# One pool of PSUM banks, one padded wave for the samples' attention, two gate buffers, the sink column on VectorE, and a new order of items in every slot

**Profiler page.** One profiled execution on the slowest core, in us unless ns is written; L12 is line 12 of the kernel. 1 busy time (PEld: TensorE's weight loads), 2 busy tenths in 40 slices (PEclk: granted clock), 3 DMA queues, 4 the chain that ended last, 5 costly groups with the idle time before them and its releaser, 6 DMA issues.

```text
span 3131.1 us, 48078 instructions; the slowest of 8 cores (3097.2 to 3131.1 us)
## 1 busy us (share of the span) xinstructions
PE 2611.2 (83%) x14672; PEld 1248.6 (40%) x14672; DVE 1844.5 (59%) x3305; ACT 1622.9 (52%) x2830; POOL 725.8 (23%) x1324
## 2 busy tenths in 40 slices
PE   4438898689994799986899779997999799978897
PEld 2125454344442354433344334433444344434343
DVE  3434486554875536854378545875488556865592
ACT  3434454654556434555355654556456645555462
POOL 1211164111322214611123111321122112311130
PEclk8768999889997899997999989998999899989899
DMA  7385787569976967855998589976988589867796
GB/s 139 49 126 107 147 143 126 96 150 171 151 123 113 169 116 149 151 95 104 186 169 153 110 182 170 153 130 128 182 158 141 112 178 174 153 121 158 144 154 142
DMA packets 169449, 440.03 MB, mean 141 GB/s; under 512 B 32608, under 2 KB 50800, under 8 KB 168816
## 3 DMA queue, kind: packets, MB, share of 16 engines
q0 software_dynamic: 103904, 335.65, 63.8%
q1 hardware_dynamic: 65296, 101.31, 12.0%
HBM read 734.06 MB, written 46.56 MB: 249 GB/s over the span
## 4 chain that ended last, share of the span: by engine, by line
PE 63%; ACT 11%; DVE 11%; issue 7%; DMA 4%; POOL 3%; SPq 2%; DVEq 0%; ACTq 0%; POOLq 0%
PE ps L592 59%; ACT L878 2%; DMA mbuf<-xp 2%; DVE xc L1317 2%; DVE Pn L1387 1%; DVE h L1221 1%; ACT Sb L1108 1%; PE ps L608 1%; ACT rr L1073 1%; DVE Sb L1372 1%; ACT rr L1064 1%; DVE mm L1297 1%; ACT mm L1079 1%; DVE ii L1310 1%; SPq L1692 1%
## 5 line engine op out<-in xcount | busy, mean ns | idle before, releaser
L592 PE MATMUL ps<-h,wslot 128*128 128x512 bf16 x6272 | 1464.9, 388 | 53.3 <-ACT rr L1064 23.6
L592 PEld LDWEIGHTS ps<-h,wslot 128*128 128x128 bf16 x6272 | 609.1, 100 | 787.6 <-issue 130.1
L1244 DVE SCALAR_TENSOR_TENSOR cvr<-ps,smalls,cvr 128x512 f32<-128x512 f32 x1024 | 699.3, 743 | 156.2 <-ACT cvr L993 155.7
L993 ACT ACTIVATE cvr<-ps,smalls 128x512 f32<-128x512 f32 x512 | 397.2, 780 | 329.2 <-PE ps L592 326.6
L592 PE MATMUL ps<-A,wslot 128*128 128x512 bf16 x2048 | 488.2, 400 | 2.4 <-DVE A L1256 2.4
L592 PEld LDWEIGHTS ps<-A,wslot 128*128 128x128 bf16 x2048 | 207.3, 102 | 265.9 <-issue 56.7
L1460 POOL DMA_DIRECT2D wslot<-wup_r x256 | 139.0, 545 | 584.9 <-PE ps L592 575.0
L890 ACT ACTIVATE sq<-ps 128x512 bf16<-128x512 f32 x128 | 76.2, 595 | 300.4 <-PE ps L592 300.3
L1146 ACT ACTIVATE sgt<-ps 128x512 f32<-128x512 f32 x128 | 76.1, 594 | 208.3 <-PE ps L592 208.2
L1200 DVE TENSOR_TENSOR mbuf<-mbuf,rstd 128x512 f32<-128x512 f32 x128 | 82.3, 684 | 163.6 <-ACT rstd L906 163.6
L1297 DVE SCALAR_TENSOR_TENSOR mm<-rr 128x1024 f32<-128x1024 f32 x32 | 39.2, 1225 | 234.9 <-ACT rr L1073 234.9
(11 more groups left out here) (158 smaller groups left out, 2932.9 us busy)
## 6 DMA issues: line engine op xcount, KB each, us to landing
wslot<-wup_r POOLq DMA_DIRECT2D x256, 512.0 KB, 8.3
wslot<-win_r POOLq DMA_DIRECT2D x144, 512.0 KB, 9.1
wslot<-wdn_r POOLq DMA_DIRECT2D x128, 512.0 KB, 7.9
xspill<-mbuf SPq DMA_DIRECT2D x96, 256.0 KB, 10.0
xin<-xspill SPq DMA_DIRECT2D x96, 256.0 KB, 8.4
wslot<-wlo_r POOLq DMA_DIRECT2D x32, 512.0 KB, 6.5
wslot<-wao_r POOLq DMA_DIRECT2D x32, 512.0 KB, 6.9
wslot<-wout_r POOLq DMA_DIRECT2D x32, 512.0 KB, 8.1
```

Source lines behind the costliest of these rows:

```text
L592: r = e.matmul(out(t), lhs(k), rhs(k), start=(k == 0), stop=(k == nk - 1))
L993: e.activation(out=cvr[:, r, vg, 0:TP], in_=t[:, :], func=AF.Identity, scale=taps(l, 2, jj), bias=tapb(l, jj)).then_inc(cv_ok.tick(s, j, v ...
L1244: x = e.scalar_tensor_tensor(out=o, in0=t[:, :], scalar=taps(l, k, jj), in1=o, op0=ALU.mult, op1=ALU.add)
```

**Old kernel.**

| | us |
|---|---|
| three runs | 3128.7, 3290.9, 3379.3 (median 3290.9) |
| the profiled execution | 3132.7 |
| its span, slowest core (core 5) | 3131.1 |
| the eight cores' spans | 3097.2 to 3131.1 |
| PE busy | 2611.2 |
| DVE busy | 1844.5 |
| ACT busy | 1622.9 |
| POOL busy | 725.8 |

**Reference program.**

```python
def layer(x):                                  # DEPTH = 2, D_MODEL = 1024
    xr, q, k, v, g = split(rmsnorm(x) @ w_in)
    # branch A: causal conv of width 4, then the RG-LRU
    xc = conv4(xr)
    r, i = sigmoid(xc @ wr + br), sigmoid(xc @ wi + bi)      # 8 diagonal blocks
    a = exp(-8 * r * softplus(-lam))
    h_t = a_t * h_{t-1} + sqrt(1 - a_t**2) * (i_t * xc_t)    # a scan over time
    # branch B: window of 128 keys, 8 query heads on 2 kv heads
    p = exp(q @ k.T / sqrt(128) + bias - m)                  # m: max over keys and the sink
    o = (p / (sum(p) + exp(sink - m))) @ v
    x = x + rmsnorm((sigmoid(gA) * (h @ wA) + sigmoid(gB) * (o @ wB)) @ w_out)
    u = conv3(rmsnorm(x) @ w_up)                             # 8192 columns
    return x + rmsnorm((gelu(u_gate) * u_val) @ w_down)
```

**Change tried.**

1. `POOLS` becomes one ring W of banks 0 to 6, with N (7) as before. Every fill takes the next bank of W.
2. `agenda(s)` reads a written list, `ORDER[s]`, with a new order of items. A weight block's last reader is looked up, so that items of one block may stand in any order.
3. Main fills come ahead of the sample fills of the same weights.
4. The samples' waves 8 to 15 become one wave 8 of 128 rows. POOL spreads the queries into `qpad` (zero but for 16 columns per unit); eight matmuls of 128x132 add up in one score region. PV keeps a pair of matmuls for each of 32 units. `qpad` lies in A, so its memset waits in slot 2 for the last down fill.
5. rr and ii become two buffers each in slots without sample mixers (`two`); a tanh waits for the scan two before.
6. DVE writes the sink column into Sb by two copies a wave; POOL's part of `ats` is gone. ACT's PT copy waits for the PV two waves before.
7. The constants become an item (`consts`), behind `n2` and the first xr in slot 0; PE and ACT start as soon as `ones_b` and the epsilons are there.

```diff
-POOLS = {"F": [0, 1, 2, 3], "M": [4, 5, 6], "N": [7]}
+POOLS = {"W": [0, 1, 2, 3, 4, 5, 6], "N": [7]}
...
+ORDER = [
+    (
+        "i1:S0 gw i1:S1 i1:S2 xrh:0 i1:S3 stat:S2 n2:S xr:0 consts xr:1 xr:2 xrh:1 kvk:0 kvk:1 conv:0 cast:0 gate:0 conv:1 xr:3 lexpa:0 xrh:2 cast:1 "
...
-    rr = mk("rr", [128, 2, TP], F32, R1 + 10240)
-    ii = mk("ii", [128, 2, TP], F32, R1 + 14336)
+    rr = [mk("rr%d" % i, [128, 2, TP], F32, R1 + off) for i, off in enumerate((10240, 24832))]
+    ii = [mk("ii%d" % i, [128, 2, TP], F32, R1 + off) for i, off in enumerate((14336, 28928))]
...
+    qpad = mk("qpad", [128, 2 * NB, 128], BF16, RA + 24576)
...
+    def two(s, g):
+
+        return 0 if sampled(mixer_of(s)) else g % 2
...
                     else:
-                        kvh, b = sample_unit(w, i)
-                        pe.wait_ge(banks.emptied("qs", s, kvh))
                         pe.wait_ge(kc_in.at(s))
                         pe.wait_ge(ksn_ok.at(s))
-                        qap, kap = qTs[:, kvh, b, :], kTs[:, kvh * NB + b, :]
-                    c0 = (i % 2) * 256
-                    r = e.matmul(t[0:nq, c0:c0 + nk], qap, kap, start=True, stop=True)
+                        pe.wait_ge(qpad_ok.at(s))
+                        for b in range(8):
+                            r = e.matmul(t[:, c0:c0 + nk], qpad[:, i * 8 + b, :], kTs[:, i * 8 + b, :], start=(b == 0), stop=(b == 7))
...
         def gate(s, g):
             p, l = mixer_of(s)
             tables(EXPS)
+            back = 1 if p == 0 else 2
...
-                    if g:
-                        act.wait_ge(scan_ok.at(s, g - 1))
+                    if g >= back:
+                        act.wait_ge(scan_ok.at(s, g - back))
...
+            for kvh in range(2):
+                col = w if w < 8 else 8 + kvh
+                e.tensor_copy(out=Sb[n % 2][:, 2 * kvh:2 * kvh + 2, 0:1], in_=sinks[l][:, col:col + 1].unsqueeze(1).to_broadcast([128, 2, 1])).then_inc(
+                    sink_ok.tick(n, kvh), 1)
...
         def skv(s):
             p, l = mixer_of(s)
             pool.wait_ge(lro_ok.at(s, 3))
+            if ffn_of(s):
+                pool.wait_ge(filled.at("f", s, 7))
+            e.memset(qpad[:], 0.0).then_inc(qpad_ok.tick(s, "zero"), 1)
             e.dma_start(out=kTs[:, :, 0:128], in_=ckT[l]).then_inc(kc_in.tick(s), 16)
...
+            for b in range(8):
+                r = e.tensor_copy(out=spread[:, :, b, b * 16:(b + 1) * 16], in_=packed[:, :, b, :])
+            r.then_inc(qpad_ok.tick(s), 1)
```

**Effect.** Faster: a run takes 11.2% less time than it did.

| | before | after |
|---|---|---|
| median of four runs, us | 3209.8 | 2777.1 |
| the profiled execution | 3132.7 | 2772.7 |
| its span, slowest core | 3131.1 | 2771.1 |
| PE busy, a core with all its records (core 5; core 0) | 2611.2 | 2511.6 |
| PE idle, the same core | 520 | 258 |

The ratio is 0.888, with a 95% interval of 0.885 to 0.890: 11.2% faster, or about 350 us. It is taken without the executions in which one die ran at a lower clock, which the median of before holds. The forecast was 2883 with a range from 2790 to 3040. The sign and most of the places were right, but 2777 lies 13 us under the range's lower end: the gain was 360 us from profile to profile where the sum had 250.

What follows compares the result with a forecast made beforehand. TensorE was taken to bound the kernel, busy 2611.2 of 3131.1 us, with idle time and low clock to win. Slot 0, down stages, slot 2, samples and x: 62 + 114 + 41 + 33 = 250; 3132.7 − 250 = 2883, range 2790 to 3040.

Steps and rivals of the forecast that it cites:

- The start and slot 0: Slot 0: earlier first gate 9, bank waits 14 and 12, x squares 11, sample waves 6, clock 10; 62 us.
- The down stages: Slots 1 to 7: bank waits and clock, 19 us in each of six slots, 35 of idle in slot 2.
- slot 5's pattern: Down stage: waits of 4.27, 2.18, 7.09 and half of 4.16 go, 16 us idle and 3 of clock.
- The heads: Slots 1 and 3: down 0's main fill hides part of the wait for As, 7 us each, 14.
- the 12.0 for As: Down 0's wait for sample work; a main fill of 6.8 us ahead hides part, leaving near 5.
- The tails: Behind down: x squares 11 us in slot 3, 8 in slot 4; slot 2 sample waves 6, clock 10 less kTs 10.
- The clock: Matmuls below full clock behind long stalls: 10 us in slot 0, 3 in each of six slots, 10 in slot 2.
- The samples' wave: Slot 2: wave 8 waits about 10 us for kTs, issued late and landing after 38.7 to 44.2.
- Sink and qpad at nothing: Sink copies on DVE taken as 0, bounds −15 and +13; eight qpad copies, 4.3 us, hide behind kTs's landing.
- Half of it: Rival: chains through ScalarE and DVE set down stage and tail, bank waits become others; 3008 us, chance 0.23.
- One ring blocks: Rival: fills wait for score banks DVE has not freed, at gate 3; 3213 us at 5 per wave, chance 0.04.
- More: Rival: slot 0's LRU chain and the tails shrink to PE's work; 2710 us with all upper bounds, chance 0.05.

Runs made afterwards that it cites:

- run 1: The kernel before with one change, all fills taking from one ring of banks 0 to 6: 0.970, 3041 us.
- run 2: The changed kernel with the order of items of the kernel before (nine waves in slots 0 and 2): 0.947, 2966 us.
- run 9: The kernel before with spare matmuls filling PE's long stalls in slots 4 to 7: 0.995, 3116 us against 3128.
- run 10: The changed kernel with the loads of the next x and of gatesw issued earlier in slot 0: 0.878, 2751 us.
- run 7: The changed kernel with POOL writing the sink column again, by the same two copies a wave: 0.891, 2794 us.
- run 11: As run 10, with the samples' scan and gl 0 later in slot 2: 0.881, 2760 us.

**Why the prediction was right, and where it was not.**

**The start and slot 0 (62 forecast, 78 measured).** The first gate at 49.9 came at 50.08; h began at 25.3 in place of 23.4, without harm, since gatesw was last. PE's busy time fell by 20 (193.7 to 173.9, where the missing records hide about one), with the mean clock from 0.78 to 0.85; the sum had 6 + 10 for the samples and the clock. Its idle time fell by 58 (151 to 93), where the sum named 46. By the waits that PE's timeline shows, the named ones gave less than that: the two for banks 18 for 26, those for squares of the next x 7 for 11, the start some 13 of idle for 9. The term that was missing is the rest, thirteen waits of at most 6.6 us before, 44 in all, which are 28 after, and 5 of small gaps.

**The down stages (149 forecast in all, 159 measured).** In slots 4 to 7 it was 16 to 19 for the forecast's 19, in slots 1 and 3 it was 33 and 36, in slot 2 21 for 35. The total came out close by luck: slots 1 and 3 gave 31 more than forecast, slot 2 and slots 4 to 7 together 21 less. Slots 1 and 3 don't have slot 5's pattern. Before, PE waited in each of them for 14 us at once, here in slot 1:

```profile
626.27 1.01 PE L784 MATMUL ps<-identb,Pn 128*128 128x128 bf16 x8 [14.07 <-DVE stt L1372]
```

With the ring alone (run 1) this is 8.9 for Pn in both. The reason came out only by half. The forecast gave the 7.09 to the ring; run 1 shows that the ring only turns it into a wait for Pn. Slot 5's stage took 95 us before, 88 with the ring alone, 85 with all buffers, 77 with the order too.

**The heads (14 forecast, 38 measured; slot 2's is 6 longer).** Slots 1 and 3 gave 15 and 18 for 7 each. I took half of the 12.0 for As, since one main fill is 6.8; all but 1.7 went. And I costed the main-first swap for As only: in slot 1 before, a sample fill also waited for hs (5.85), and that went too.

**The tails: the step that failed (25 forecast, 85 measured).** "I take the pattern of slot 5 for slots 1, 3, 4, 5, 6 and 7" was a pattern of the down stage, and nothing was taken for what follows it but the x squares (11 and 8) and, in slot 2, 6 of sample waves and 10 − 10. Measured were 13 in slot 1, 31 in slot 2, and 10, 16 and 15 in slots 4 to 6; in slot 7 it was 1 here and some 9 on the other seven cores. The rows were in the trace: in slot 5's tail PE waited 1.74 for scores and four times for squares of the statistic (1.46, 1.67, 1.97 and 1.97), such as

```profile
2172.02 0.38 PE L608 MATMUL ps<-sq,ones_b 128*128 128x512 bf16 x1 [1.46 <-ACT sq L890]
...
2187.30 0.38 PE L608 MATMUL ps<-sq,ones_b 128*128 128x512 bf16 x1 [1.97 <-ACT sq L890]
```

The new order puts fills between them, and run 2 shows that in slot 5 little but the order does this. The x squares in slot 3 went the other way: the wait of 12.9 is gone, but one of 6.48 for a score bank and three of 4.38, 2.64 and 2.64 for squares stand in that tail now, and it is as long as before. The 6.48 and slot 7's 6.79 come from bias loads that reach VectorE late; the forecast had no term for these.

With slot 0's 16 these are 16 + 10 + 24 + 60 = 110 us, which is what separates 2883 from the profiled 2772.7.

**The clock: a mis-sized term.** The sum had 10 + 18 + 10 = 38 us. The same shortfall, cut the other way: PE's busy time fell by 100, of which some 6 to 11, by the forecast's own estimate, are the saved transposes of the samples. I counted 3 us of clock per slot. The two stalls of slot 5's down stage cost 2.7 and 2.5 in the fills behind them, as run 9 shows, and in slot 5 PE's busy time fell by 6.5 there and 5 in the tail (a little of it missing records). So idle was 262 where the sum had about 206 (250 − 38 − 6), and busy 100 where it had 44: each some 55 short.

The Trainium skill (TensorE: Matmul & The Clock Gate, "Part 1: The HAM clock gate") describes two clock states, 1.2 and 2.4 GHz, and says that idling throttles the array and activity releases it. The rows agree. Behind the stall of 7.09, before, the granted clock (the column behind the count) is 0.50:

```profile
2125.00:2130.00 5.00, 1.94 (x12) 0.50 0.72 126
```

and at the same place with that stall filled it is 1.00:

```profile
2120.00:2130.00 10.00, 9.14 (x55) 1.00 0.81 185
```

**The samples' wave.** Wave 8 of slot 2 was to wait about 10 for kTs. It waited 0.17, but right behind it gl waited 10.53 for a wlo block that had queued beside the same loads:

```profile
882.12 2.72 PE L797 MATMUL ps<-kTs,qpad 128*128 128x132 bf16 x32 [0.17 <-issue]
...
897.10 2.29 PE L619 MATMUL ps<-lro,wslot 128*128 128x512 bf16 x5 [10.53 <-DMA wslot<-wlo_r]
```

The place and the size fit, the waiter was another. In run 10, wave 8 does wait for kTs, 4.04 us.

**Sink and qpad at nothing.** For the sink the 0 was too low by 11 at most (run 7), within its bounds. The eight qpad copies took 2.11 us, hardly held by DVE (0.23 each, the longest 0.74), well ahead of kTs. The memset ahead of them was priced only as POOL's own time, and that was a miss, below.

**The rivals.** "Half of it" named the right mechanism, a bank wait that becomes one for Pn or PT; it is what the ring does without the order. "One ring blocks" did not decide the time with seven banks, though the sign named for it, a fill that waits for a score bank, stands in slot 3's tail with 6.48 us; at five banks it cost 70 us. "More" had 0.05 and the time just entered it; it should have had more, since what the sum left out, tails, heads and the rest of the clock, had one sign.

**What to carry to other kernels.**

A wait for a buffer is worth no more than the distance to the next wait in the chain behind it: the ring alone brought 93 us, everything but the order 167, and the order on top another 185. Cost a change of order in every stretch, the tails too, and add to each stall of several microseconds on TensorE some 2 us (0.6 to 2.7 here) for the clock behind it. Loads that are needed first should be issued ahead of bulk copies on the same queue, and bulk copies need something that paces them. Look at more than the slowest core: 9 us of this kernel's slot 7 are on one core alone.

**What the runs showed of the hardware.**

POOL's memset of qpad holds DVE. In slot 2 after, on DVE, POOL and PE:

```profile
837.45 5.18 DVE L1430 TENSOR_SCALAR Pn<-Sb,stt 128x128 bf16<-128x128 f32 x4
...
838.81 3.68 POOL L1644 MEMSET qpad<- 128x4096 bf16 x1 [0.18 <-POOL lro L1610]
...
842.78 0.90 PE L811 MATMUL ps<-identb,Pn 128*128 128x128 bf16 x7 [8.95 <-DVE Pn L1430]
...
846.38 2.11 POOL L1659 COPY qpad<-qTs 128x64 bf16<-128x64 bf16 x8
```

Four such operations take 1.07 us elsewhere (at 148.91, say), here 5.18, and they end with the memset; in slot 0 it is the same (5.25 beside a memset of 3.67). In each place the memset begins just before one of them, and that one takes 3.67 for its usual 0.34. The line's own view (shortest, median, longest in ns):

```profile
L1430 DVE TENSOR_SCALAR Pn<-Sb,stt x264: 282/348/3674, 106.7 to 2510.5; 128x256 bf16<-128x256 f32 x112, 128x128 bf16<-128x128 f32 x16, 128x132 bf16<-128x132 f32 x4
```

PE's longest wait for Pn, 8.95, holds this: 3.3 us of it are the memset. The first 3.6 of it lie ahead of the four operations, while DVE does the scan of the last gates, and run 11 showed that the samples' scan has no part in it. The Trainium skill (SBUF — State Buffer, "SBUF: two separate sides") says that a POOL operation that starts first holds the port pair it shares with VectorE for its whole length; the rows agree. I had cited that section for the other direction, copies held by DVE, which did not occur. To zero qpad elsewhere was not tried, so what it would bring stays open.

A stall's clock price doesn't grow with its length: on average 1.7 us behind 3.4, 2.3 behind 4.3, 2.4 behind 7.1 and 1.7 behind 12.2 to 12.6 us.
